# Three edits in the gated delta chain of a decoder step: who counts the first conv tap, where the decay exponentials stand, and when weight remainders are computed

## The diff under test

GpSimd, not ScalarE, raises `tap_added` for a channel's first tap, so ScalarE no longer waits there. The three exponentials of `R` leave ScalarE's `R` step and become a step of their own, `exps`, ahead of the next product of the tile and behind the fill between. VectorE's weight remainder, which stood at the first quarter of a fill unit, becomes a step `rest` that stands behind the next chain product whose name does not begin with x. Nothing is computed that was not computed before.

```diff
@@ the list of steps
         queues = [(fill, len(fill), 0.0, total), (pools, len(pools), 14.0, early), (ptaps, len(ptaps), 5, early)]
+        held = []
+
+        def later(step):
+            kind, x = step
+            return [("rest", x[0] + 2)] if kind == "part" and x[1] == 0 else []
+
         for t, n in CHAIN:
+            if (t, "R") in CHAIN[:CHAIN.index((t, n))] and ("exps", t) not in STEPS:
+                STEPS += [("exps", t)]
             STEPS += [("delta", (t, n))]
+            if n[0] != "x":
+                STEPS += held
+                held = []
...
                 while todo and len(todo) > most and count - len(todo) < count * (done - lo) / (hi - lo) \
                         and (todo is fill or ready(todo[0])):
+                    held += later(todo[0])
                     STEPS += [todo.pop(0)]
+        STEPS += held
...
+        HELD = [x - 2 for kind, x in STEPS if kind == "rest"]
@@ GpSimd
             def tap(l, i, k):
 
-                if k == 0:
-                    return
                 n = tap_at(l, i, k)
                 pool.wait_ge(tap_made, n)
+                if k == 0:
+                    if n > 1:
+                        pool.wait_ge(tap_added, n - 1)
+                    pool.sem_inc(tap_added, 1)
+                    return
                 pool.wait_ge(tap_added, n - 1)
@@ ScalarE
                 ins.then_inc(tap_made, 1)
-                if k == 0:
-                    act.wait_ge(tap_made, n)
-                    if n > 1:
-                        act.wait_ge(tap_added, n - 1)
-                    act.sem_inc(tap_added, 1)
...
                 elif name == "R":
-                    act.wait_ge(arg_made, l * 3 + t + 1)
-                    act.activation(dec[0:r, :, 0:r], dec[0:r, :, 0:r], ACT.Exp, scale=-1.0).then_inc(dec_made, 1)
-                    act.activation(eg[:, :, 0:r], b4, ACT.Exp).then_inc(inc, 1)
-                    act.activation(decT[0:r, :, 0:r], decT[0:r, :, 0:r], ACT.Exp).then_inc(eg_made, 1)
+                    pass
...
+            def exps(l, t):
+                j, r = number(l, t, "R"), rows(t)
+                b4 = dbank(j)[:, 0:4 * r].rearrange("p (h n) -> p h n", h=H)
+                act.wait_ge(arg_made, l * 3 + t + 1)
+                act.activation(dec[0:r, :, 0:r], dec[0:r, :, 0:r], ACT.Exp, scale=-1.0).then_inc(dec_made, 1)
+                act.activation(eg[:, :, 0:r], b4, ACT.Exp).then_inc(consumed(j)[0], 1)
+                act.activation(decT[0:r, :, 0:r], decT[0:r, :, 0:r], ACT.Exp).then_inc(eg_made, 1)
...
+                    elif kind == "exps":
+                        exps(l, x)
@@ VectorE
             def part(l, u, p):
 
-                if p == (2 if u == U_WO + 1 else 3 if (l, u) == (1, 1) else 0) and u < U_WO + 6:
+                if p == (2 if u == U_WO + 1 else 3 if (l, u) == (1, 1) else 0) and u < U_WO + 6 and u not in HELD:
                     wrest(l * NU + u + 2)
...
+                    elif kind == "rest":
+                        wrest(l * NU + x)
```

## The computation

```python
p = h @ w_in                                         # one projection for all branches
y_pool, _ = pool_mixer(p[..., pool columns], ...)
glu = a * sigmoid(b)
c, _ = causal_depthwise(glu, buf_conv, w_dw)         # 31 taps on 512 channels
c = silu(layer_norm(c + b_dw, conv_ln_g, conv_ln_b)); y_conv = c @ w_conv_out
...
gc = cumsum(g)                                       # gated delta rule, in chunks
decay = exp(where(causal, gc_i - gc_j, -inf))
N = einsum(kb, k) * decay * strict
Tm = solve(eye + N, eye)
u, w = Tm @ (v * beta), Tm @ (kb * exp(gc))
attn = einsum(q, k) * decay
vnew = u - w @ S;  o = (q * exp(gc)) @ S + attn @ vnew;  S = S * exp(gc_last) + kd.T @ vnew
...
mixed = sig(gA) * y_pool + sig(gB) * y_conv + sig(gC) * y_dn
x = LN(alpha * x + mixed @ w_out);  x = LN(alpha * x + FFN(x))
```

## Where the time went without the edit

| what | value |
|---|---|
| time, median of 3 | 1538.08 us (1532.22, 1538.2, 1538.08) |
| profiled execution, time / span | 1533.28 us / 1531.7 us |
| TensorE matmul busy | 1429.7 us, 93% |
| VectorE busy | 1105.8 us, 72% |
| ScalarE busy | 890.7 us, 58% |
| GpSimd busy | 298.8 us, 20% |
| mean granted TensorE clock | 0.971 |

### Its profile

How to read it: one execution, slowest core, us unless ns; L and a number is a source line. 1 busy time by engine, 2 the same in 40 slices (tenths; PEclk the granted TensorE clock), 3 DMA queues, 4 the chain that set the end, 5 groups by cost and what they waited for, 6 DMA issues and landing times. The chain is left out here.

```text
span 1531.7 us, 22821 instructions
## 1 busy us (share of the span) xinstructions
PE 1429.7 (93%) x8591; PEld 1300.6 (85%) x8591; DVE 1105.8 (72%) x1542; ACT 890.7 (58%) x1597; POOL 298.8 (20%) x295
## 2 busy tenths in 40 slices
PE   7999899999799999989998989998999999999995
PEld 7889898888699999878898988885788888888883
DVE  6867766759745354388676666696798899889984
ACT  5667686633434244356676766333577687677772
POOL 0057585000000000100475760000400000000001
PEclk9999999999999999999998999999899999999997
DMA  6322224413355355233322244135698998899870
GB/s 264 122 100 83 83 83 116 166 56 104 138 166 180 110 152 158 118 114 114 108 84 83 83 116 166 56 104 196 230 349 331 343 369 330 302 389 354 292 298 36
DMA packets 59078, 269.65 MB, mean 176 GB/s; under 512 B 9233, under 2 KB 9873, under 8 KB 50129
## 3 DMA queue, kind: packets, MB, share of 16 engines
q1 hardware_dynamic: 57552, 263.11, 48.7%
q0 software_dynamic: 1408, 4.99, 0.9%
HBM read 258.21 MB, written 9.86 MB: 175 GB/s over the span
## 5 line engine op out<-in xcount | busy, mean ns | idle before, releaser
L1071 PE MATMUL ps<-Xh,Wl 128*128 128x320 f32 x964 | 326.8, 339 | 20.9 <-DVE Wl L1926 7.8
L2070 DVE TENSOR_TENSOR ml<-mraw,mh 128x1408 fp32r<-128x1408 f32 (+1 forms) x216 | 307.0, 1459 | 35.7 <-ACT mh L954 35.4
L954 ACT ACTIVATE mh<-mraw 128x1408 fp32r<-128x1408 f32 (+1 forms) x216 | 267.4, 1254 | 103.5 <-PE ps L1410 78.9
L581 POOL TENSOR_TENSOR cacc<-cacc,G 128x320 f32<-128x320 f32 x240 | 250.8, 1045 | 280.7 <-ACT G L729 251.9
L1072 PE MATMUL ps<-Xl,Wh 128*128 128x320 f32 x964 | 303.7, 315 | 0.0
L1073 PE MATMUL ps<-Xh,Wh 128*128 128x320 f32 x964 | 303.5, 315 | 0.0
L1931 DVE TENSOR_TENSOR Wl<-raw,Wh 128x1024 fp32r<-128x1024 f32 x137 | 181.5, 1325 | 91.6 <-ACT Wh L658 91.0
L1071 PEld LDWEIGHTS ps<-Xh,Wl 128*128 128x128 f32 x964 | 187.0, 194 | 29.7 <-issue 8.9
L1072 PEld LDWEIGHTS ps<-Xl,Wh 128*128 128x128 f32 x964 | 187.1, 194 | 3.2
L1073 PEld LDWEIGHTS ps<-Xh,Wh 128*128 128x128 f32 x964 | 186.4, 193 | 0.0
L658 ACT ACTIVATE Wh<-raw 128x1024 fp32r<-128x1024 f32 x137 | 143.6, 1050 | 36.6 <-PE ps L1073 29.0
(11 more groups left out here) (351 smaller groups left out, 2844.1 us busy)
## 6 DMA issues: line engine op xcount, KB each, us to landing
mraw<-w_moe SPq DMA_DIRECT2D x128, 704.0 KB, 8.4
raw<-w_mix SPq DMA_DIRECT2D x67, 1024.0 KB, 4.9
mraw<-w_moe SPq DMA_DIRECT2D x88, 512.0 KB, 4.7
fraw<-w_ffn SPq DMA_DIRECT2D x44, 512.0 KB, 3.6
fraw<-w_ffn SPq DMA_DIRECT2D x16, 704.0 KB, 4.1
Ss<-st_delta SPq DMA_DIRECT2D x2, 2048.0 KB, 9.2
o_delta_s<-Ss SPq DMA_DIRECT2D x8, 512.0 KB, 2.8
raw<-w_mix SPq DMA_DIRECT2D x4, 512.0 KB, 4.6
```

The costliest lines, as they stand in the source:

```text
L581: pool.tensor_tensor(cacc[:, i, :], cacc[:, i, :], G[:, 20 + n % 4, :], ALU.add).then_inc(tap_added, 1)
L954: act.activation(mh[:, n % MS, 0:w], mraw[:, n % MRAW, 0:w], ACT.Copy).then_inc(m_hi, 1)
L1071: pe.matmul(out, wl, xh, start=start, stop=False)
L2070: dve.tensor_tensor(ml[:, n % MS, 0:w], mraw[:, n % MRAW, 0:w], mh[:, n % MS, 0:w].bitcast(f32), ALU.subtract).then_inc(m_lo, 1)
```

## Expected

TensorE was taken to bound the kernel, its matmuls filling 93% of the span; 7 us from holes, 4 us of clock and 1 us from small waits made 12 us, from 1538 to 1526 us, range 1517 to 1535 (8 in 10).

## Timing with the edit

The kernel now needs 1.6% less time.

The changed kernel takes 1511.12 us (median of 4, 1508.19 to 1513.03) against 1537.84 us before: a ratio of 0.984, 95% interval 0.9809 to 0.9871. That is 26.7 us less, where 12 us were forecast with 1517 as the lower end.

The account below looks back on a forecast made before the run.

Parts of the forecast that it names:

- the 5.0 us hole: TensorE's longest wait for the eviction NN in the delta chain; nearly all of 10.5 us in four times, one per layer.
- 3 to 4 us in each layer: Part of TensorE's hole before the eviction NN that the change was to take away, together 7 us.
- worth nothing by themselves: Most of ScalarE's 11.6 us and VectorE's 91.0 us of waiting, said to lie beside a busy TensorE; no gain.
- One microsecond more: Gain of one microsecond expected from TensorE's small waits for evictions in the chain.
- The clock term of 4 us: About half of 3.4 and 5.4 us of lost clock around the holes, expected back once the hole shrinks: 4 us.
- The other side: Remainders come after TensorE reaches their weight unit: 0.5 to 1 us at some twenty units, near 1546; over 0.5% slower, 0.06.

## Looking back

### Why the prediction was wrong

The direction was right and the size was not: 12 us were forecast, from 1538 to 1526 us, and 26.7 us came (1511.12 us, ratio 0.984, interval 0.9809 to 0.9871).

**The main cause.** ScalarE took three exponentials in the chain's step `R` as soon as VectorE's exponents were there, and stood up to 2.3 us for them while the rounded weights of another weight unit, from which VectorE computes that unit's remainder and which needed nothing from the chain, waited behind. VectorE, in its own fixed order, stood for those weights ahead of the next evictions, and TensorE for the evictions. The kernel before shows it in layer 0, second tile (ScalarE's first exponential, its rounded weights, VectorE's remainder; start, us, idle before):

```profile
171.87 0.63 ACT L857 ACTIVATE YY<-YY 128x512 f32<-128x512 f32 x1 [2.11 <-DVE decT L1829]
173.41 1.05 ACT L658 ACTIVATE Wh<-raw 128x1024 fp32r<-128x1024 f32 x1
174.48 1.22 DVE L1931 TENSOR_TENSOR Wl<-raw,Wh 128x1024 fp32r<-128x1024 f32 x1 [2.71 <-ACT Wh L658]
```

2.11 us of standing and the exponentials, then the weights, and 2.71 us in which VectorE had nothing that it was allowed to do. Moving the exponentials behind the weights, alone, brought a ratio of 0.9901 (medians 1521.31 against 1535.51 us); undoing that one edit in the changed kernel left a ratio of 0.9922. So about half of the gain hangs on this edit, and it is the only one of the three whose removal costs more than the intervals can hide. Alone it is not clearly ahead of the edit that holds VectorE's remainders back behind the next chain product, which brought 0.9921 with an overlapping interval.

The Trainium skill, "TensorE: Matmul & The Clock Gate", section "Architectural detail: the array is 16× 32×32, not 1× 128×128", says that the queues of ScalarE and VectorE are strictly first in, first out. The trace agrees: both engines stood with ready work behind the waiting instruction, 2.11 and 2.71 us in the rows above.

**The step that failed first: where the 5.0 us hole came from.** The prediction read it from the rows just ahead of the eviction `NN`: 2.11 us for which ScalarE stood at its own count of the first conv tap, 0.78 us for which VectorE then waited for rounded weights, 1.22 us of remainder, 4.1 us together. The first two are one wait seen on two engines: VectorE's 0.78 us are what was left of ScalarE's 2.11, so the true sum there is 2.0 us. The missing part lay ten microseconds earlier, the 2.71 us behind `R`, after which VectorE was never idle until it reached the weights ahead of `NN`. So the hole is 2.71 + 0.78 + 1.22 = 4.7 of the 5.0 us. The runs bear the split out. With the exponentials alone moved the hole fell to 2.2 us, near 0.78 + 1.22; with the tap count moved as well to 1.5 us, near 1.22; with the remainders alone held to 0.9 us; with all three it is gone. With the tap count alone moved to GpSimd it stayed at 4.8 us: the 0.78 us of waiting went, but the remainder behind it took 1.77 us instead of 1.22. The term sized "3 to 4 us in each layer" was really the full 5.0, and the moved tap count, which was to bring most of it, brought under 0.2 us.

**Exponentials "worth nothing by themselves".** The prediction set down most of the waits that the late exponentials take away, 11.6 us of ScalarE at `R`, as lying beside a busy TensorE, and gave them no term. At the first tile the same wait made a second hole in each layer, 2.7 us before the eviction `kT` (5.4 us in all), that was not in the sum. In layer 0 of the kernel before it looks as follows; the chain's first tile runs here, well ahead of the 140 us given as its start with the profile before (start, us, idle before):

```profile
79.88 1.23 DVE L1931 TENSOR_TENSOR Wl<-raw,Wh 128x1024 fp32r<-128x1024 f32 x1 [2.71 <-ACT Wh L658]
82.80 0.63 PE L1218 MATMUL ps<-con,kT 128*128 128x128 f32 x4 [2.68 <-DVE kT L1801]
```

The hole closes with the exponentials moved alone, stays at 2.7 us with the count moved alone and at 2.3 us with the remainders held alone.

**"One microsecond more" from the small waits.** Before the change TensorE waited 5.3 us for `YY` and 3.0 us for `XX` in the chain; neither is left in the changed kernel. Against that stand 5.9 us that came new before `T`, two products behind `NN` in the serial chain. All in all, TensorE's idle time fell by 20.7 us (102.0 to 81.3), where the terms for holes and small waits came to 8.

**The clock term of 4 us did not come, net.** It was half of the 3.4 and 5.4 us lost at a low clock around the two holes. In layer 0 that stretch did recover: the granted clock in 180 to 200 us went from 0.83 to 1.00. But in the 45 us where the chain of layer 0 runs out (280 to 325 us after, 296 to 341 before) it went from 0.92 to 0.77, which is 45 us x 0.15 = 6.8 us lost, and the mean over the span is 0.970 against 0.971. The gain is idle time, not clock. Part of the lower clock has a place in the rows. With the remainders held, TensorE waits 1.90 us there for the remainder of an activation, `Xl`, instead of 0.84, and the matmul behind the wait already runs at the lower clock (0.61 against 0.38 us; after, then before):

```profile
291.45 0.61 PE L1090 MATMUL ps<-Xh,Wl 128*128 128x320 f32 x1 [1.90 <-DVE Xl L1788]
306.78 0.38 PE L1071 MATMUL ps<-Xh,Wl 128*128 128x320 f32 x1 [0.84 <-DVE Xl L1769]
```

All four kernels with held remainders have this 1.90 us wait and a stretch of low clock at it or within a microsecond of its end, 3 to 7 us long by the granted clock in windows of 2.5 us; the four others have 0.84 us and no such stretch. A later stretch of low clock, which all eight kernels have, is 7 to 14 us long (7 before, 14 after), with one profile each; why its length differs stays open.

**The other side happened only in small, and elsewhere.** Remainders held behind a chain product were to come after TensorE reaches their weight units. Its wait for the remainders of those units is 3.8 us in 6 times before and after. But a held remainder also delays what VectorE does behind it: in all four kernels with held remainders one of 1.88 to 1.90 us stands right ahead of the second tile's `T`, and TensorE's longest wait for `T` there is 3.0 us in the changed kernel (2.5 and 1.7 us in two of the others, none in the fourth, where the hole falls on `NT`), against at most 0.7 us without them. With the wait for `Xl` (3.8 us in all instead of 1.7) this is what the held remainders cost.

**How the parts overlap.** Alone the three edits save 0.25% (tap count), 0.99% (exponentials) and 0.79% (remainders), 2.03% together, but all at once 1.6%. Held remainders alone cut VectorE's wait for rounded weights from 91.0 to 28.2 us, so they pay for much the same wait as the exponentials; on top of both ScalarE edits they moved the ratio only from 0.9861 to 0.984, inside the intervals. The tap count, added to the held remainders alone, turned 2.8 us of TensorE's waiting per layer for `NT` into 2.5 us for `T`, and the ratio stayed (0.9921, 0.9922). Once the exponentials are moved and one of the other two edits is in, these runs do not settle whether the third is worth anything.

### What to carry to other kernels

When an engine with a fixed order stands in front of the bottleneck, do not stop at the row just ahead of the late result: go back to the last time that engine was idle, add up every stand and every foreign piece of work since then, and count a wait that passes from one engine to the next only once. The Trainium skill, "Perfetto Trace Analysis", section "Optimization Strategy", says to find the gaps of the limiting engine and what blocks it; the trace agrees (102.0 us of gaps became 81.3), but the blocker was two engines back, at ScalarE behind VectorE. Work that nobody waits for soon (exponentials used several products later) belongs behind work that feeds another engine's queue, and an engine's total of waiting says little: VectorE's waits for rounded weights were 68.6 us with both ScalarE edits and 10.2 us with all three, at ratios of 0.9861 and 0.984 whose intervals overlap.

### What the runs showed of the hardware

TensorE's granted clock fell to the lower of its two levels (1.2 of 2.4 GHz) without a long wait ahead of it. In the changed kernel it did so twice in the 45 us from 280, over which it averaged 0.77 with TensorE busy for 42.5 us. The first time was at a wait of 1.90 us, the longest that the trace shows there: a matmul of 320 columns started 0.27 us behind the one before it from 292 to 297 us, and 0.15 us behind it once the clock was back. In the kernel with the remainders alone held, the same wait of 1.90 us was followed by three matmuls at the full clock before it fell. The second time was within 64 matmuls of 16 columns each, from 297.79 to 308.5 us, in which the trace shows no wait of TensorE at all; the clock is 0.50 in the 5 us from 305. The kernel before ran the same 64 matmuls from 310.38 us, and its clock, 0.92 over the whole 45 us, fell only there.
